# Two-layer hybrid encoder with product-key experts: another schedule of buffers and queues for the down weights of blocks 32 to 55

## The chip, the cores and the metric

The kernel runs on one core of one Trainium2 chip. The metric is the device time of one execution in microseconds (us), as the median of several runs; lower is better. Before the change three runs took 1500.75, 1501.04 and 1506.45 us.

## What is computed

The input is 256 tokens of 1024 floats. Each of two layers has a token mixer (layer 0: dilated attention and pooling, layer 1: a spatial gating unit) and, behind it, a retrieval of experts, which takes most of the time. The change touches only the first half of the retrieval. Cut to that, the reference is:

```python
q = (ht @ w_q).reshape(T, PEER_HEADS, 2, PEER_HALF_DIM)
scores = jnp.einsum('thic,hikc->thik', q, sub_keys)
sv, si = lax.top_k(scores, PEER_TOPK)
...
best, ci = lax.top_k(cand, PEER_TOPK)
expert = (i1 * PEER_N_KEYS + i2)
gate = jax.nn.softmax(best, axis=-1)
...
hid = jax.nn.gelu(jnp.einsum('cd,ckd->ck', xb, w_down[eb]))
return jnp.einsum('ck,ckd->cd', gb * hid, w_up[eb])
```

There are 16384 experts in each layer, and each token uses 128 of them. All data are float32.

## The kernel before

**The work.** The kernel computes 160 of the 256 tokens (the dense ones) against all 16384 experts, in 128 blocks of 128 experts, since those tokens together use most of the experts anyhow; the other 96 tokens get the rows of their own experts by indirect DMA. For each layer there is first the mixer and the queries, then the down stage (the hidden values of all experts), then the up stage (their outputs).

**The down stage.** `down(b)` (line 1292, on TensorE) waits until the 512 KB of down weights of block b have arrived and until a PSUM bank is free, and does eight matmuls of 128x128 by 128x160 (L1042 is the helper `mm`, which all matmuls go through). ScalarE takes the result through GELU into `block_of(b)`, which is the stretch b * 160 to (b + 1) * 160 of each partition of `arena`, the activations' buffer (L877). While TensorE goes through blocks 0 to 72, VectorE does the search for the best experts (scores, candidates, indices). At block 73 (`IDS_AT`) the indices are turned, and from block 76 (`G_FROM`) on the gates of the dense tokens are multiplied in.

**Places for the weights.** `DOWN_RAW` = 8 places are buffers of their own: `raw` 0 to 3 and `w_raw` 0 to 3. For the first blocks there are `EXTRA` = 8 more, 4 KB per partition each, in a part of `arena` that the hidden values of those blocks have not reached yet (`extra`, from `EXTRA_AT` on). So blocks 0 to 31 rotate through 16 places, and from block 32 on the blocks rotate through 8. `down_slot` (line 433) gives the place of a block and `down_arrival` (line 440) the semaphore and value that tell of its arrival.

**Who loads them.** SP (SyncE) issues its loads in the order in which they are written, on one DMA queue (q1 in the trace). Each load waits until the block that had the place before has been used (`w_used`, counted by TensorE). The loop at line 548 loads blocks 16 to 39 in that way, and between blocks 23 and 24 two loads of up weights (`load_up`). Behind the loop SP waits for `idg_done` (the gates of the first 128 tokens) and issues four small copies of gates (L559). From block `MORE_GATES_AT` = 40 to block 79 the loads are shared: SP loads the even blocks (`load_down_even`), and ScalarE the odd ones, on its own queue (q10), from `load_between` (line 944), which stands behind the GELU of the block that had the place:

```python
n = b + DOWN_RAW
if MORE_GATES_AT <= n < ALONE_FROM and n % 2:
    j = n % DOWN_RAW
    nc.scalar.dma_start(down_raw[j], wd_d[l, n]).then_inc(down_arrival(j, l)[0], 16)
```

From block 80 (`ALONE_FROM`) on SP loads all blocks.

**The gathered rows.** GpSimd (POOL) issues one indirect DMA for each of 96 rows of picks of the sparse tokens (`gather`, line 617; L635 in the trace; 128 rows of 4 KB, 512 KB in all), on the software queue q0. At most `IN_FLIGHT` = 5 are under way. The first 53 are also held to a pace: gather q waits until TensorE has used `pace(q)` = q * 71 // 53 blocks. VectorE multiplies the rows with the tokens in the pauses of the search (L1605), which frees their places.

**The ones.** A part of `arena` between the end of block 75 and the scores is filled with ones (`write_ones`, line 884, L890, eleven writes by ScalarE, one behind each GELU from `ONES_FROM` + 4 = 34 on); the gates are multiplied into it from block 76 on.

Of the kernel before, what the change touches and what calls it, by code (L numbers as in the profile page):

```python
# [19 lines left out]
DM = 1024  # L20
# [24 lines left out]
BLOCKS = KEYS  # L45
RAW = 4
# [10 lines left out]
DENSE = SEQ - DENSE_FROM  # L57
# [5 lines left out]
DOWN_RAW = 8  # L63
EXTRA = 8
WIDE = DOWN_RAW + EXTRA
WIDE_TO = 2 * WIDE
ROWS = PICKS + MORE
GATHERS = 2 * ROWS
TGROUPS = DENSE // TOK
POOL_TOK = TOK // 2  # L70
IN_BLOCKS, OUT_BLOCKS, Q_BLOCKS = 16, 8, 16
MIX_BLOCKS = IN_BLOCKS + OUT_BLOCKS + Q_BLOCKS
Q_FROM = IN_BLOCKS + OUT_BLOCKS
UP_FROM = MIX_BLOCKS + BLOCKS
LAYER = UP_FROM + BLOCKS
# [3 lines left out]
PIECES, PIECE_AT = 4, (4, 7, 20, 25)  # L79
EARLY_SCORES_BEFORE, EARLY_HEADS = 10, RH // 2  # L80
SCORE_BANKS = (0, 1, 0, 1, 4, 5, 6, 7)
MORE_AT, MORE_TAKE_AT, MORE_GATES_AT = 26, 34, 40
ALONE_FROM = 80
G_FROM = 76
DOWN_BANKS = (0, 1, 4)
SLOTS = len(DOWN_BANKS)
G_TO = G_FROM + TGROUPS
ONES_FROM, ROWS_AT, ONES = 30, 8, 432

# [7 lines left out]
def dots_after(b):  # L97

    return EARLY + max(0, min(ROWS - EARLY, (b - G_FROM - 1) * (ROWS - EARLY) // 48))

# [11 lines left out]
def row_of(n):  # L112

    if SPARSE_FIRST <= n < EARLY:
        return True, n - SPARSE_FIRST
    if n >= ROWS - MORE_LAST:
        return True, n - PICKS
# [13 lines left out]
def ring_uses():  # L131

    filled, last, uses = [0] * RING, [None] * RING, []
    for n in range(LAYERS * GATHERS):
        q = n % GATHERS
        slot = (q + RING_FIRST) % RING if q < ROWS else (q - ROWS) % UP_RING
        uses.append((slot, filled[slot], last[slot]))
# [41 lines left out]
QT_AT = 9216  # L179
# [5 lines left out]
HN_AT = 30720  # L185
GF_AT = 13312
EXTRA_AT, EXTRA_SOON = 4608, 4
assert EXTRA_AT + EXTRA_SOON * DM <= QT_AT and ONES_FROM + RAW - 2 >= WIDE_TO - 1
assert all(WIDE + DOWN_RAW + k <= (EXTRA_AT + k * DM) // DENSE for k in range(EXTRA))
RING_AT = BLOCKS * DENSE  # L190
SC_AT = (RING_AT, RING_AT - HALVES * KEYS - (24 + RH) * CAND)
EQ_AT = SC_AT[1] + HALVES * KEYS
CD_AT = EQ_AT + 24 * CAND
HT_AT = RING_AT + RING * DM
assert HT_AT + 2 * DM <= BLOCKS * SEQ
# [8 lines left out]
assert HT_AT + DC * DENSE <= BLOCKS * SEQ and UPT_AT + DC * SEQ <= UPT_FREE_AT * DENSE and UPT_AT + DC * SEQ <= PROJ_AT  # L204
assert CD_AT + RH * CAND <= RING_AT and G_FROM * DENSE <= SC_AT[1]
assert BS_AT + GROUPS <= SMALL_FREE_AT * DENSE and GF_AT + DM <= GF_FREE_AT * DENSE
# [7 lines left out]
def build_trunk(nc, x_d, consts_d, gfin_d, tab_d, iota_d, lncount_d, poolm_d, poolw_d,  # L214
                pscale_d, wm_d, ws_d, bs_d, cnorm_d, subk_d, wd_d, wu_d, gff_d, rows_d, up_rows_d, out_d):
    ctx = ExitStack()
    with ctx:
# [100 lines left out]
        row_index = ret[:, IDX_AT:IDX_AT + PICKS].bitcast(U32)  # L318
        more_index = ret[:, IDX_AT + PICKS:IDX_AT + ROWS].bitcast(U32)
        row_hid, more_hid = ret[:, HID_AT:HID_AT + PICKS], ret[:, HID_AT + PICKS:HID_AT + ROWS]  # L320
        both_hid = ret[:, HID_AT:HID_AT + ROWS]
# [51 lines left out]
        extra_full = [sem(f"extra_full{s}") for s in range(EXTRA)]  # L373
# [27 lines left out]
        whi_done, wlo_pool, w_used = sem("whi_done"), sem("wlo_pool"), sem("w_used")  # L401
# [21 lines left out]
                for j in range(slots):  # L423
                    body(i * slots + j, j)

        narrow_from = WIDE_TO // WIDE
        down_fills, mix_fills = narrow_from + (BLOCKS - WIDE_TO) // DOWN_RAW, MIX_BLOCKS // RAW
        fills = mix_fills + down_fills


        down_raw = [raw[:, s, :] for s in range(RAW)] + [w_raw[:, s, :] for s in range(WHI)]

        def down_slot(b):

            j = b % WIDE
            if b < WIDE_TO and j >= DOWN_RAW:
                return extra[j - DOWN_RAW]
            return down_raw[b % DOWN_RAW]

        def down_arrival(b, l):  # L440

            j = b % WIDE
            if b < WIDE_TO and j >= DOWN_RAW:
                return extra_full[j - DOWN_RAW], (l * narrow_from + b // WIDE + 1) * 16
            j, filled = b % DOWN_RAW, b // WIDE if b < WIDE_TO else narrow_from + (b - WIDE_TO) // DOWN_RAW
            if j < RAW:
                return raw_full[j], (l * fills + mix_fills + filled + 1) * 16
            return down_full[j - RAW], (l * down_fills + filled + 1) * 16
# [15 lines left out]
        def _(sp):  # L464
            for l in range(LAYERS):
# [37 lines left out]
                def load_extra(b, k):  # L503
                    sp.dma_start(extra[k], wd_d[l, b]).then_inc(extra_full[k], 16)
# [6 lines left out]
                def load_down(b, j):  # L511
                    row = wd_d[l, bass.ds(b, 1)].rearrange("b p n -> p (b n)")
                    if j < RAW:
                        sp.dma_start(raw[:, j, :], row).then_inc(raw_full[j], 16)
                    else:
                        sp.dma_start(down_raw[j], row).then_inc(down_full[j - RAW], 16)
# [28 lines left out]
                    sp.dma_start(up_pair(p), wu_d[l, bass.ds(q, 1)].rearrange("b p n -> p (b n)")  # L545
                                 ).then_inc(up_full[p], 16)

                for j in range(WIDE + DOWN_RAW):
                    if j == DOWN_RAW:
                        for p in range(UP_EARLY):  # L550
                            load_up(p, p)
                    sp.wait_ge(w_used, l * LAYER + MIX_BLOCKS + j + 1)
                    if DOWN_RAW <= j < WIDE:
                        load_extra(WIDE + j, j - DOWN_RAW)
                    else:
                        load_down(WIDE + j, j % DOWN_RAW)
                sp.wait_ge(idg_done, TILES * l + 1)
                for i in range(PARTS):
                    sp.dma_start(more_gate[i * MORE:(i + 1) * MORE, :],  # L559
# [1345 lines left out]
```

## Time and profile before

| what | value |
|---|---|
| median of three runs | 1501.04 us |
| the profiled execution | 1499.63 us, span from first to last instruction 1497.8 us |
| TensorE granted clock, mean over the span | 0.996 |
| layer 0, down stage until the indices (156 to 322 us) | 166.0 us, TensorE busy 165.7 us, VectorE 143.9, ScalarE 45.3, moved 396 GB/s |
| layer 1, the same (885 to 1056 us) | 171.0 us, TensorE busy 168.3 us, VectorE 145.2, ScalarE 45.8, moved 393 GB/s |

How to read it: the page has the busy time of each engine (PE is TensorE's matmuls, PEld its loads of weights, DVE VectorE, ACT ScalarE, POOL GpSimd), and the trace gives for a stretch what each engine did, what ended its idle time, and how many bytes each DMA queue moved. The changed loads belong to the two stretches in the last two rows of the table. A time such as 243.23 is in us from the start of the span. Layer 1 does in its down stage what layer 0 does.

### The profile page before, as it was taken

How to read it: one execution, taken by the hardware profiler on the slowest of the kernel's cores; microseconds unless marked ns; L12 is line 12 of the kernel's file. 1: busy time of each engine (PE TensorE's matmuls, PEld its weight loads, DVE VectorE, ACT ScalarE, POOL GpSimd, SP SyncE). 2: the span in 40 equal slices, each digit the busy share in tenths (PEclk: the TensorE clock that was granted, in tenths of full speed). 3: DMA queues.
4: the chain of work that ended last, by engine and by line, in shares of the span. 5: the costliest groups of instructions: out<-in, count | busy, mean ns of one | idle time of the engine just before them, and what ended most of it. 6: DMA issues, size and time to landing. Idle time of an engine off the chain costs nothing.

```text
span 1497.8 us, 28995 instructions
## 1 busy us (share of the span) xinstructions
PE 1470.0 (98%) x10604; PEld 1436.4 (96%) x10604; DVE 913.3 (61%) x2981; ACT 488.9 (33%) x1206; POOL 735.3 (49%) x632
## 2 busy tenths in 40 slices
PE   8999999999999999999999999999999999999996
PEld 6889999999999999999988999999999999999996
DVE  1744999748875444354633499995587834444654
ACT  5663323258870000000065532221888400000001
POOL 6577232348885233343467843323688733333540
PEclk9999999999999999999999999999999999999998
DMA  6456999999999999999945679999899999999994
GB/s 224 160 189 216 359 408 407 406 356 341 361 356 412 415 417 416 417 415 417 376 152 199 212 238 408 407 407 399 319 346 361 372 417 416 416 416 417 415 397 182
DMA packets 126273, 522.86 MB, mean 349 GB/s; under 512 B 14800, under 2 KB 15056, under 8 KB 109392
## 3 DMA queue, kind: packets, MB, share of 16 engines
q1 hardware_dynamic: 56752, 240.01, 42.7%
q0 software_dynamic: 55296, 201.35, 33.9%
q10 hardware_dynamic: 14112, 80.04, 13.1%
q8 instruction: 65, 1.06, 0.3%
q14 instruction: 48, 0.39, 0.1%
HBM read 519.22 MB, written 1.05 MB: 347 GB/s over the span
## 4 chain that ended last, share of the span: by engine, by line
PE 85%; DMA 6%; issue 2%; ACT 2%; DVE 2%; POOL 2%; SPq 0%; DVEq 0%; POOLq 0%; ACTq 0%
PE ps L1042 85%; DMA arena<-in_rows,ret 2%; DMA raw<-in_wd 2%; POOL w_lo L614 2%; DMA spare<-in_wu 1%; PE ps L1050 1%; ACT arena L693 0%; SPq L559 0%; ACT w_hi L705 0%; ACT hT_hi L720 0%; DMA xs<-in_x 0%; DVE xs L1814 0%; DMA raw<-in_wm 0%; DVE arena L1605 0%; DVE xs L1778 0%
## 5 line engine op out<-in xcount | busy, mean ns | idle before, releaser
L1042 PE MATMUL ps<-arena,raw 128*128 128x160 f32 (+1 forms) x2688 | 379.2, 300 | 3.0 <-DMA raw<-in_wd 3.0
L1042 PE MATMUL ps<-arena,w_raw 128*128 128x160 f32 (+1 forms) x2688 | 377.4, 299 | 1.1 <-DVE arena L1732 1.1
L635 POOL DMA_INDIRECT arena<-in_up_rows,ret x192 | 206.5, 1076 | 347.3 <-DVE oh_buf L1745 181.7
L1042 PEld LDWEIGHTS ps<-arena,raw 128*128 128x128 f32 x2688 | 369.8, 191 | 3.5 <-DMA raw<-in_wd 3.5
L1042 PEld LDWEIGHTS ps<-arena,w_raw 128*128 128x128 f32 x2688 | 368.2, 190 | 1.5 <-issue 1.5
L635 POOL DMA_INDIRECT arena<-in_rows,ret x192 | 200.9, 1046 | 257.9 <-DMA arena<-in_rows,ret 72.3
L1745 DVE SCALAR_TENSOR_TENSOR oh_buf<-arena,ret,oh_buf 128x1024 f32<-128x1024 f32 x126 | 163.0, 1294 | 171.7 <-DMA arena<-in_up_rows,ret 165.1
L614 POOL TENSOR_TENSOR w_lo<-raw,w_hi 128x1024 fp32r<-128x1024 f32 x80 | 193.9, 2433 | 93.4 <-PE ps L1042 67.3
L1042 PE MATMUL ps<-arena 128*128 128x160 f32 (+5 forms) x1336 | 184.6, 302 | 0.5 <-DMA spare<-in_wu 0.4
L1042 PEld LDWEIGHTS ps<-arena 128*128 128x128 f32 (+2 forms) x1336 | 178.0, 189 | 3.2 <-issue 1.8
L1605 DVE SCALAR_TENSOR_TENSOR arena<-arena,ps 128x1024 f32<-128x1024 f32 x128 | 153.8, 1216 | 4.0 <-DMA arena<-in_rows,ret 4.0
L1745 DVE SCALAR_TENSOR_TENSOR ret<-arena,ret 128x1024 f32<-128x1024 f32 x62 | 79.7, 1285 | 113.5 <-DMA arena<-in_up_rows,ret 109.9
L651 POOL TENSOR_SCALAR oh_buf<-iota,ret 128x128 f32<-128x128 f32 x160 | 126.6, 795 | 26.8 <-issue 12.4
L999 ACT ACTIVATE arena<-ret 32x1024 f32<-32x1024 f32 x6 | 6.3, 1054 | 395.7 <-PE ps L1042 139.1
L877 ACT ACTIVATE arena<-ps 128x160 f32<-128x160 f32 x152 | 46.0, 302 | 243.6 <-PE ps L1042 223.6
L705 ACT ACTIVATE w_hi<-raw 128x1024 fp32r<-128x1024 f32 x80 | 83.5, 1060 | 80.8 <-DMA raw<-in_wm 53.6
L933 ACT ACTIVATE ret<-iota,ret 128x128 f32<-128x128 f32 x320 | 100.8, 386 | 2.6 <-PE ps L1042 2.6
L1671 DVE SCALAR_TENSOR_TENSOR arena<-iota,ret,ps 128x54 f32<-128x54 f32 x512 | 100.3, 269 | 0.0
L1726 DVE TENSOR_TENSOR arena<-arena,ps 128x512 f32<-128x512 f32 x80 | 55.0, 688 | 67.4 <-PE ps L1042 34.5
L1605 DVE SCALAR_TENSOR_TENSOR arena<-arena,spare 128x1024 f32<-128x1024 f32 x64 | 77.5, 1223 | 19.7 <-DMA arena<-in_rows,ret 19.6
L1042 PE MATMUL ps<-oh_buf,ret 128*128 128x128 f32 x640 | 84.4, 275 | 1.1 <-ACT ret L941 1.1
L1042 PE MATMUL ps<-arena,spare 128*128 (+1 forms) x576 | 82.2, 299 | 0.0
(149 smaller groups left out, 1799.8 us busy)
## 6 DMA issues: line engine op xcount, KB each, us to landing
raw<-in_wd SPq DMA_DIRECT2D x92, 512.0 KB
w_raw<-in_wd SPq DMA_DIRECT2D x92, 512.0 KB
raw<-in_wm SPq DMA_DIRECT2D x80, 512.0 KB
low_rows<-in_wu SPq DMA_DIRECT2D x18, 1024.0 KB
arena<-in_wu SPq DMA_DIRECT2D x18, 1024.0 KB
arena<-in_wd SPq DMA_DIRECT2D x32, 512.0 KB, 13.9
raw<-in_wu SPq DMA_DIRECT2D x14, 1024.0 KB
raw<-in_wu ACTq DMA_DIRECT2D x14, 1024.0 KB
```

What stands on the lines that cost most here:

```text
L614: nc.gpsimd.tensor_tensor(w_lo[:, s % WLO, :], raw[:, s, :], whs[:, s].bitcast(F32), ALU.subtract).then_inc(wlo_pool, 1)
L635: nc.gpsimd.indirect_dma_start(ring[s], None, table, bass.IndirectOffsetOnAxis(ap=index, axis=0)).then_inc(row_full[s], 16)
L651: nc.gpsimd.tensor_scalar(oh1g[:, g % 2, k, :], iota[:, :], i1T[:, t:t + 1], gT[:, t:t + 1], ALU.is_equal, ALU.mult).then_inc(oh1_pool, 1)
L705: nc.scalar.activation(whs[:, s], raw[:, s, :], ACT.Copy).then_inc(whi_done, 1)
L877: nc.scalar.activation(block_of(b), down_psum(b % SLOTS), ACT.Gelu_apprx_tanh).then_inc(h_done, 1)
L933: nc.scalar.activation(oh2[:, g % 2, k, :], iota[:, :], ACT.Abs, scale=-1.0, bias=i2T[:, t:t + 1]).then_inc(oh2_far, 1)
L1042: return nc.tensor.matmul(out, lhsT, rhs, start=start, stop=stop, skip_group_check=shared)
L1050: last = nc.tensor.transpose(ps[:, bank + banks[i], o:o + P], src[:, t, c * P:(c + 1) * P], ident[:, :])
L1605: nc.vector.scalar_tensor_tensor(row, row, 1.0, more_rows if more else h_rows, ALU.mult, ALU.mult, accum_out=(more_hid if more else row_hi ...
L1671: step(nc.vector.scalar_tensor_tensor(found[:, (j * 8 + k) % 24, :], places, cif[:, t, n:n + 1], pay[:, h, :], ALU.is_equal, ALU.mult, acc ...
L1726: nc.vector.tensor_tensor(part, part, gates, ALU.mult).then_inc(gmul_done, 1)
L1745: ins = nc.vector.scalar_tensor_tensor(out, row, coef[:, j:j + 1], out, ALU.mult, ALU.add)
```

## The change

Blocks 32 to 55 now rotate through twelve places: the eight of `raw` and `w_raw`, and `extra` 4 to 7, which the hidden values reach only with block 54. SP's loop goes to block 55, each load behind the last user of its place, so that in this stretch the load of a block waits for the block twelve before it instead of eight. The four small copies of gates, and the sharing with ScalarE's queue, begin at block 56. The ones lie partly over `extra` 7, so they are written behind blocks 58 to 68. The rest of the kernel is as it was.

```diff
+MIDDLE, MIDDLE_EXTRA = DOWN_RAW + EXTRA // 2, EXTRA // 2
+MIDDLE_TO = WIDE_TO + 2 * MIDDLE
...
-MORE_AT, MORE_TAKE_AT, MORE_GATES_AT = 26, 34, 40
+MORE_AT, MORE_TAKE_AT, MORE_GATES_AT = 26, 34, MIDDLE_TO
...
-ONES_FROM, ROWS_AT, ONES = 30, 8, 432
+ONES_FROM, ROWS_AT, ONES = 54, 8, 432
...
+        def down_place(b):
+
+            if b < WIDE_TO:
+                return b % WIDE, b // WIDE
+            if b < MIDDLE_TO:
+                j, filled = (b - WIDE_TO) % MIDDLE, WIDE_TO // WIDE + (b - WIDE_TO) // MIDDLE
+                return j if j < DOWN_RAW else j + EXTRA - MIDDLE_EXTRA, filled
+            return b % DOWN_RAW, narrow_from + (b - MIDDLE_TO) // DOWN_RAW
...
-                for j in range(WIDE + DOWN_RAW):
-                    if j == DOWN_RAW:
+                for b in range(WIDE, MIDDLE_TO):
+                    if b == WIDE + DOWN_RAW:
                         for p in range(UP_EARLY):
                             load_up(p, p)
-                    sp.wait_ge(w_used, l * LAYER + MIX_BLOCKS + j + 1)
-                    if DOWN_RAW <= j < WIDE:
-                        load_extra(WIDE + j, j - DOWN_RAW)
+                    j, filled = down_place(b)
+                    last = max(n for n in range(b) if down_place(n)[0] == j)
+                    sp.wait_ge(w_used, l * LAYER + MIX_BLOCKS + last + 1)
+                    if j >= DOWN_RAW:
+                        load_extra(b, j - DOWN_RAW)
                     else:
-                        load_down(WIDE + j, j % DOWN_RAW)
+                        load_down(b, j)
```

`MIDDLE` is 12 and `MIDDLE_TO` 56. The order on SP, from the load of block 24 on, before (`arena` is the `extra` places, `stats` takes the small copies of gates; the loop that begins with the ISA row loads the even blocks, from block 40 on):

```order
L504 DMA arena<-in_wd 128x1024 [waits w_used] x8
L514 DMA raw<-in_wd 128x1024 [waits w_used] x4
L516 DMA w_raw<-in_wd 128x1024 [waits w_used] x4
L559 DMA stats<-ret 32x32 [waits idg_done]
L559 DMA stats<-ret 32x32 x3
L422 UNCONDITIONAL_BRANCH
```

and now, from the same load on (the lines of the changed program are 11 to 13 higher):

```order
L515 DMA arena<-in_wd 128x1024 [waits w_used] x8
L525 DMA raw<-in_wd 128x1024 [waits w_used] x4
L527 DMA w_raw<-in_wd 128x1024 [waits w_used] x4
L515 DMA arena<-in_wd 128x1024 [waits w_used] x4
L525 DMA raw<-in_wd 128x1024 [waits w_used] x4
L527 DMA w_raw<-in_wd 128x1024 [waits w_used] x4
L515 DMA arena<-in_wd 128x1024 [waits w_used] x4
L572 DMA stats<-ret 32x32 [waits idg_done]
```

Sixteen loads have come between block 39 and the small copies: 40 to 43 in `extra` 4 to 7, 44 to 51 in `raw` and `w_raw`, 52 to 55 in `extra` 4 to 7 again. Eight of them, the odd ones, were ScalarE's. On ScalarE, behind the GELU of block 32, before:

```order
L890 ACTIVATE arena<-consts 128x432
L914 ACTIVATE ret<-ret 32x32 x4
L877 ACTIVATE arena<-ps 128x160
L949 DMA raw<-in_wd 128x1024
L890 ACTIVATE arena<-consts 128x432
L877 ACTIVATE arena<-ps 128x160
```

and now, where L890 is the GELU (L877 before) and L927 are the four small copies that stood at L914:

```order
L890 ACTIVATE arena<-ps 128x160 x6
L927 ACTIVATE ret<-ret 32x32 x4
L890 ACTIVATE arena<-ps 128x160 x17
L962 DMA raw<-in_wd 128x1024
L890 ACTIVATE arena<-ps 128x160 x2
L962 DMA raw<-in_wd 128x1024
```

ScalarE's first load of down weights has moved behind the GELU of block 49, from that of block 33, and the writes of ones behind it.

## Rows read from the trace of the kernel before

**Rows 1.** The page: the span; busy us, share of the span and instructions by engine

```profile
span 1497.8 us, 28995 instructions
PE 1470.0 (98%) x10604; PEld 1436.4 (96%) x10604; DVE 913.3 (61%) x2981; ACT 488.9 (33%) x1206; POOL 735.3 (49%) x632
```

**Rows 2.** What TensorE waited for: us in total, times, longest

```profile
PE ps L1050 <- DMA xs<-in_x: 5.7, 1, 5.7
PE ps L1042 <- DMA raw<-in_wd: 3.0, 2, 2.7
...
PE ps L1042 <- ACT ret L941: 1.1, 1, 1.1
```

**Rows 3.** TensorE's timeline, layer 0, blocks 32 to 47: start, us, four blocks a row

```profile
225.38 8.86 PE L1042 MATMUL ps<-arena,raw 128*128 128x160 f32 x64
234.07 8.86 PE L1042 MATMUL ps<-arena,w_raw 128*128 128x160 f32 x64
243.23 8.96 PE L1042 MATMUL ps<-arena,raw 128*128 128x160 f32 x64 [0.31 <-DMA raw<-in_wd]
252.03 8.86 PE L1042 MATMUL ps<-arena,w_raw 128*128 128x160 f32 x64
```

**Rows 4.** TensorE's timeline, layer 1, blocks 32 to 47

```profile
955.74 8.86 PE L1042 MATMUL ps<-arena,raw 128*128 128x160 f32 x64
964.43 8.86 PE L1042 MATMUL ps<-arena,w_raw 128*128 128x160 f32 x64
975.99 10.63 PE L1042 MATMUL ps<-arena,raw 128*128 128x160 f32 x64 [2.70 <-DMA raw<-in_wd]
986.46 8.86 PE L1042 MATMUL ps<-arena,w_raw 128*128 128x160 f32 x64
```

**Rows 5.** The chain that ended last: the load of block 40, from issue to arrival

```profile
227.89 15.30 DMA raw<-in_wd
...
958.26 17.68 DMA raw<-in_wd
```

**Rows 6.** DMA queues, 200 to 230 us: packets, MB, share of the 16 engines

```profile
q0 software_dynamic: 1673, 6.12, 51.3%
q1 hardware_dynamic: 1679, 6.11, 51.1%
```

**Rows 7.** DMA queues, 245 to 275 us

```profile
DMA packets 3374, 12.24 MB, mean 408 GB/s; under 512 B 393, under 2 KB 393, under 8 KB 3370
...
q0 software_dynamic: 1266, 4.59, 38.5%
q1 hardware_dynamic: 1087, 3.92, 32.7%
q10 hardware_dynamic: 1017, 3.69, 30.9%
```

**Rows 8.** DMA queues, 227.89 to 243.19 us

```profile
q1 hardware_dynamic: 777, 2.15, 36.1%
```

**Rows 9.** DMA queues, 958.26 to 975.94 us

```profile
q1 hardware_dynamic: 860, 2.45, 35.6%
```

**Rows 10.** GpSimd's timeline: gathers of layer 0, in brackets the idle time before and its end

```profile
231.98 0.93 POOL L635 DMA_INDIRECT arena<-in_rows,ret  x1 [1.64 <-DMA arena<-in_rows,ret]
235.03 0.93 POOL L635 DMA_INDIRECT arena<-in_rows,ret  x1 [2.12 <-PE ps L1042]
```

**Rows 11.** SP's queue, layer 0: start, us, the four small copies of gates

```profile
209.68 6.62 SPq L559 DMA_DIRECT2D stats<-ret  x4
```

**Rows 12.** ScalarE's timeline, layer 0: a GELU, ScalarE's first load, a write of ones

```profile
229.92 0.30 ACT L877 ACTIVATE arena<-ps 128x160 f32<-128x160 f32 x1 [0.42 <-PE ps L1042]
229.93 0.33 ACTq L949 DMA_DIRECT2D raw<-in_wd  x1
230.31 0.56 ACT L890 ACTIVATE arena<-consts 128x432 f32<-128x432 f32 x1
232.10 0.30 ACT L877 ACTIVATE arena<-ps 128x160 f32<-128x160 f32 x1 [1.22 <-PE ps L1042]
```

More of the change, by code:

```diff
@@ L187 @@
 EXTRA_AT, EXTRA_SOON = 4608, 4
-assert EXTRA_AT + EXTRA_SOON * DM <= QT_AT and ONES_FROM + RAW - 2 >= WIDE_TO - 1
+assert EXTRA_AT + EXTRA_SOON * DM <= QT_AT and ONES_FROM + RAW - 2 >= MIDDLE_TO - 1
 assert all(WIDE + DOWN_RAW + k <= (EXTRA_AT + k * DM) // DENSE for k in range(EXTRA))
+assert all(MIDDLE_TO - EXTRA + k <= (EXTRA_AT + k * DM) // DENSE for k in range(MIDDLE_EXTRA, EXTRA))
+assert MIDDLE_TO % DOWN_RAW == 0
 RING_AT = BLOCKS * DENSE
@@ L424, in blocks @@
                     body(i * slots + j, j)
-        narrow_from = WIDE_TO // WIDE
-        down_fills, mix_fills = narrow_from + (BLOCKS - WIDE_TO) // DOWN_RAW, MIX_BLOCKS // RAW
+        narrow_from = WIDE_TO // WIDE + (MIDDLE_TO - WIDE_TO) // MIDDLE
+        down_fills, mix_fills = narrow_from + (BLOCKS - MIDDLE_TO) // DOWN_RAW, MIX_BLOCKS // RAW
         fills = mix_fills + down_fills
         down_raw = [raw[:, s, :] for s in range(RAW)] + [w_raw[:, s, :] for s in range(WHI)]
+        def down_place(b):
[5 more added lines that the diff above has]
+            return b % DOWN_RAW, narrow_from + (b - MIDDLE_TO) // DOWN_RAW
         def down_slot(b):
[L435 to L438, printed above, removed]
+            j, _ = down_place(b)
+            return extra[j - DOWN_RAW] if j >= DOWN_RAW else down_raw[j]
         def down_arrival(b, l):
[L442 to L445, printed above, removed]
+            j, filled = down_place(b)
+            if j >= DOWN_RAW:
+                per_layer = narrow_from if j - DOWN_RAW >= MIDDLE_EXTRA else WIDE_TO // WIDE
+                return extra_full[j - DOWN_RAW], (l * per_layer + filled + 1) * 16
             if j < RAW:
@@ L546, in load_up @@
                                  ).then_inc(up_full[p], 16)
-                for j in range(WIDE + DOWN_RAW):
-                    if j == DOWN_RAW:
+                for b in range(WIDE, MIDDLE_TO):
+                    if b == WIDE + DOWN_RAW:
                         for p in range(UP_EARLY):
                             load_up(p, p)
-                    sp.wait_ge(w_used, l * LAYER + MIX_BLOCKS + j + 1)
-                    if DOWN_RAW <= j < WIDE:
-                        load_extra(WIDE + j, j - DOWN_RAW)
+                    j, filled = down_place(b)
+                    last = max(n for n in range(b) if down_place(n)[0] == j)
+                    sp.wait_ge(w_used, l * LAYER + MIX_BLOCKS + last + 1)
+                    if j >= DOWN_RAW:
+                        load_extra(b, j - DOWN_RAW)
                     else:
-                        load_down(WIDE + j, j % DOWN_RAW)
+                        load_down(b, j)
                 sp.wait_ge(idg_done, TILES * l + 1)
```

## The prediction

> **What bounds the kernel now.** I read the page first, then TensorE's waits, then its timeline in the two stretches that the change touches, then the bytes of each DMA queue there. TensorE is busy for 1470.0 of 1497.8 us [rows 1]. The largest of its waits is the first load of the inputs, 5.7 us; the down weights come next with 3.0 us in two waits [rows 2]. So any gain must come out of few us, while every us that TensorE waits more is a us of the result.
>
> The timeline tells more than the list of waits. A row of four blocks begins 8.69 us after the one before it (225.38 to 234.07) [rows 3], so a block takes 8.69 / 4 = 2.173 us. In layer 0, block 40 should have begun at 234.07 + 8.69 = 242.76 and began at 243.23, and the next row came 8.80 us later instead of 8.69: 0.47 + 0.11 = 0.58 us lost. In layer 1 it should have begun at 964.43 + 8.69 = 973.12 and began at 975.99, and the next row came 10.47 us later: 2.87 + 1.78 = 4.65 us lost [rows 4]. Together **5.2 us**: that is all that the loads of these blocks cost, and the most that the change can win there.
>
> Why block 40 is late: its load is issued at 227.89, when block 32 has been used, and takes 15.30 us; in layer 1 it takes 17.68 us [rows 5]. The 7 blocks between last 7 x 2.173 = 15.2 us. The load is slow because the queues are full: together they move 408 GB/s [rows 7], and SP's queue has loads in front of it. From issue to arrival q1 moved 2.15 MB in layer 0 and 2.45 MB in layer 1 [rows 8, 9]. A block is 512 KB or 0.524 MB; so (2.15 - 0.52) / 0.524 = 3.1 blocks stood ahead of block 40 in layer 0, and (2.45 - 0.52) / 0.524 = 3.7 in layer 1.
>
> The view of the queues shows how the bandwidth is split. While only q1 (SP's loads) and q0 (the gathers) are active, each gets half: 6.11 and 6.12 MB in 30 us [rows 6], or 0.204 MB/us for q1, **2.57 us per block**. TensorE wants one every 2.173 us, so its lead shrinks. Once ScalarE loads the odd blocks on q10, there are three shares: 4.59, 3.92 and 3.69 MB in 30 us [rows 7]. The weights then get (3.92 + 3.69) / 30 = 0.254 MB/us, a block every 2.07 us, enough for TensorE; but q1 by itself falls to 3.92 / 30 = 0.131 MB/us, **4.01 us per block**.
>
> **The change, part by part.**
>
> *Loads earlier.* With twelve places the loads of blocks 40 to 55 are issued four blocks (8.7 us) earlier than with eight. Block 40 would stand in the queue at 219 instead of 227.89. Its wait, the larger part of the 5.2 us, goes.
>
> *Second queue later.* The eight odd loads 41 to 55 of each layer go from q10 to q1, so the weights keep one share of two for 16 blocks more. What is late next is block 56, the first for which SP has eight places again, and the blocks just before it. I count the blocks that q1 has to land until block 56 is there. At 227.9 there are 3.1 blocks up to block 39, then 40 to 55, then 56: 20.1. ScalarE opens q10 when block 49 has been used, at 242.76 + 10 x 2.173 = 264.5 without any wait. In these 36.6 us q1 moves, at half of the bandwidth, 36.6 x 0.204 = 7.5 MB or 14.2 blocks. That is one end. The other end is that the gathers take less than their half: `pace` lets one go per 71 / 53 = 1.34 blocks, that is per 2.91 us, and the gather at 235.03 was indeed released by TensorE's count [rows 10]. Then q0 moves 0.524 / 2.91 = 0.180 MB/us, and q1 gets 12.24 / 30 - 0.180 = 0.228 MB/us: 8.3 MB, 15.9 blocks, 2.30 us each. So 5.9 or 4.2 blocks are left when q10 opens. At 4.01 us each they need 23.6 or 16.8 us, and block 56 lands at 288.1 or 281.3. It is due at 242.76 + 16 x 2.173 = 277.5: **10.6 or 3.8 us late**.
>
> Layer 1, with 3.7 blocks ahead at 958.26 and the same 36.6 us until 994.9, has 20.7 - 14.2 = 6.5 or 20.7 - 15.9 = 4.8 blocks left, lands block 56 at 1020.9 or 1014.1, and wants it at 973.12 + 34.8 = 1007.9: **13.0 or 6.2 us late**.
>
> One thing softens this. When TensorE waits, ScalarE issues no load for q10, and q1 gets its half back. If that held fully from the due time on, q1 would have moved 13.0 us x 0.131 = 1.70 MB by then and the rest at 0.204 MB/us: of 4.2 and 4.8 blocks (2.20 and 2.52 MB) there remain 0.50 and 0.82 MB, or 2.4 and 4.0 us; of 5.9 and 6.5 blocks 1.39 and 1.71 MB, or 6.8 and 8.4 us.
>
> So the new waits of both layers are 6.4 us (gathers at their pace, softened), 10.0 (at their pace, not softened), 15.2 (half each, softened) or 23.6 (half each, not softened). I take **10.0**, since the row at 235.03 shows the pace reached before the stretch begins, and since the loads that q10 already has keep it busy into the wait. Less the 5.2 us that go: +4.8 us, with ends of +1.2 and +18.4.
>
> *The small copies of gates.* They took SP 6.62 us [rows 11] and now stand ahead of block 56, whose load may only go 11 us after that of block 55 (block 48 used against block 43 used: 5 x 2.173). They fit in between. SP issues them at about 242.76 + 4 x 2.173 = 251.5, and ScalarE wants them at block 76, at 242.76 + 36 x 2.173 = 321: nothing.
>
> *ScalarE.* Eight issues of 0.33 us leave it; eleven writes of 0.56 us move from blocks 34 to 44 to blocks 58 to 68. Around a GELU there is 1.22 us idle in 2.18 us with a write and a load beside it [rows 12], the same company as later. Nothing; were the cover gone, 11 x 0.56 = 6 us per layer would reach TensorE.
>
> **Sum.** +4.8 us on the profiled execution's 1499.63 gives 1504.4; that execution is 1.4 us below the median, so against the median of 1501.04 I forecast **1505.8 us**. What a measurement can tell from no change is about 0.5%, 7.5 us: the forecast lies within it.
>
> **The rivals.**
>
> *The early loads suffice, faster.* If q1 lands a block every 2.17 us in those 36.6 us (16.9 blocks, 3.2 left, 13.0 us), block 56 is on time, and all 5.2 us are won: 1501.0 - 5.2 = 1495.8 us. For it speak that the gathers have their pace at 235.03, and that a share of the weights that did not hang on the number of queues would be the 2.07 us per block of [rows 7]. Against it, q1 alone got 2.57 us [rows 6], and even pace leaves 2.30. It is decided by whether the gathers take less than 0.167 MB/us.
>
> The Trainium skill (DMA: Bandwidth & Descriptors, Rules for kernel authors) says that spreading DMAs over SP, ACT and GpSimd doesn't help bandwidth. By that rule the second queue was worth nothing, and this rival would hold; the total of 408 GB/s agrees with it, the weights' 51% against 64% of the shares does not.
>
> *The gathers keep half, clearly slower.* If they are behind their pace until block 56, the new waits are 15.2 us softened: +10.0, 1511 us. For it: rows 6 show half over 30 us, and the gather at 231.98 was released by an arrival, not by TensorE [rows 10]. Against it: 2.57 us per gather is faster than the pace of 2.91, so they catch up.
>
> *ScalarE is late with the ones or the loads* in blocks 56 to 73, for up to 6 us per layer: 1501 + 12 = 1513 us. The idle time in [rows 12] speaks against it.
>
> **How the numbers follow.** The forecast, +1.2 to +7.5 us, has 0.52; the early loads sufficing (-5.2 to +1.2) 0.22; the gathers keeping half (over +7.5) 0.22; the rest 0.04, half of it ScalarE. Faster by over 0.5% is more than the 5.2 us there are to win: 0.02. Slower by over 0.5%: 0.23. Within: 0.75. The range of 1497 to 1511.5 leaves out the best part of the first rival and the worst part of the second, about 0.1 each.
>
> **What would show it.** In the profile after, the wait at block 40 must be gone in both layers; a wait of TensorE for the down weights must stand between blocks 50 and 58, 3 to 7 us per layer, longer in layer 1; q1 and q0 must have half each, or q1 slightly more, until about 265 us. No wait there: the first rival. Waits of over 7 us per layer, with gathers released by arrivals alone: the second. A wait for ScalarE in blocks 56 to 76: the third. I am wrong altogether if the waits stay at 5.2 us or turn up at block 32 or behind block 80.

## The result and the profile after

The changed kernel takes **1518.23 us** (median of four runs, 1517.07 to 1519.16), the kernel before 1500.89 us on the same chip: a ratio of 1.0116, 95% interval 1.0092 to 1.0141. It is slower by some 17 us, where 1505.8 was forecast and the range ended at 1511.5. The profiled execution took 1518.61 us, 19.0 us more in its span than before [rows 1]:

```profile
span 1516.8 us, 28939 instructions
...
PE 1477.9 (97%) x10604; PEld 1439.4 (95%) x10604; DVE 911.7 (60%) x2981; ACT 488.9 (32%) x1206; POOL 727.7 (48%) x632
```

What TensorE waited for (us in total, times, longest), beside [rows 2], where the down weights had 3.0 us in two waits. They now have 13.5 us in ten, and `arena<-in_wd` are the four places in the activations' buffer:

```profile
PE ps L1055 <- DMA raw<-in_wd: 6.0, 2, 3.6
...
PE ps L1055 <- DMA arena<-in_wd: 5.4, 6, 1.5
...
PE ps L1055 <- DMA w_raw<-in_wd: 2.1, 2, 1.1
PE ps L1055 <- issue: 1.3, 1, 1.3
```

The timeline says where. Layer 0, from block 40 on (start, us; x16 is one block; in brackets the idle time before and what ended it), beside [rows 3]:

```profile
242.67 7.29 PE L1055 MATMUL ps<-arena 128*128 128x160 f32 x48
251.02 2.44 PE L1055 MATMUL ps<-arena 128*128 128x160 f32 x16 [1.07 <-DMA arena<-in_wd]
253.58 10.12 PE L1055 MATMUL ps<-arena,raw 128*128 128x160 f32 x64
...
267.34 6.97 PE L1055 MATMUL ps<-arena,w_raw 128*128 128x160 f32 x48 [1.08 <-DMA w_raw<-in_wd]
274.61 2.44 PE L1055 MATMUL ps<-arena 128*128 128x160 f32 x16 [0.29 <-DMA arena<-in_wd]
278.28 2.44 PE L1055 MATMUL ps<-arena 128*128 128x160 f32 x16 [1.23 <-DMA arena<-in_wd]
281.70 4.94 PE L1055 MATMUL ps<-arena 128*128 128x160 f32 x32 [0.98 <-DMA arena<-in_wd]
289.13 10.64 PE L1055 MATMUL ps<-arena,raw 128*128 128x160 f32 x64 [2.49 <-DMA raw<-in_wd]
```

and layer 1, beside [rows 4] (the wait put down to "issue" is one for block 52, of whose arrival the trace lacks records):

```profile
983.83 8.86 PE L1055 MATMUL ps<-arena 128*128 128x160 f32 x64
...
1007.78 5.00 PE L1055 MATMUL ps<-arena,w_raw 128*128 128x160 f32 x32 [1.07 <-DMA w_raw<-in_wd]
1014.03 2.44 PE L1055 MATMUL ps<-arena 128*128 128x160 f32 x16 [1.25 <-issue]
1016.79 2.44 PE L1055 MATMUL ps<-arena 128*128 128x160 f32 x16 [0.31 <-DMA arena<-in_wd]
1020.71 5.00 PE L1055 MATMUL ps<-arena 128*128 128x160 f32 x32 [1.48 <-DMA arena<-in_wd]
1029.26 11.58 PE L1055 MATMUL ps<-arena,raw 128*128 128x160 f32 x64 [3.55 <-DMA raw<-in_wd]
```

Read the starts, not only the brackets: a row that begins late and shows no idle time, as the one at 253.58, holds smaller waits of its own. Block 40 is on time in both layers. In layer 0, TensorE is 2.2 us late at block 44 against 2.173 us a block, 8.6 at block 54, 11.7 at block 56 and 13.5 from block 58 on. In layer 1 it is 0.5 late at block 48, 6.5 at 54, 10.7 at 56 and 13.4 from block 58 on. So the two stretches lose 13.48 + 13.39 = 26.87 us where they lost 5.23, or 21.6 us more. About 2.6 us come back further on, where waits of before are gone, 1.1 us for ScalarE [rows 2] and 1.1 us for VectorE among them. That leaves the 19.0 us of the spans.

What is lost behind block 56, 1.8 us in layer 0 and 2.7 in layer 1, is no wait: the weights of blocks 57 and 58 are there before TensorE is done with the block ahead. It is TensorE's clock. Around the longest wait of each layer the granted clock (PEclk in the view, behind the five engines' busy times) falls from 1.00 to 0.50, or from 2.4 to 1.2 GHz, in layer 0 from 290.5 to 293.9 us and in layer 1 from 1027.8 to 1034.6:

```profile
core 0: us, PE busy (x) PEld busy (x) DVE busy (x) ACT busy (x) POOL busy (x), PEclk, DMA share, GB/s
290.50:293.90 3.40, 3.40 (x15) 3.40 (x15) 3.40 (x17) 0.75 (x2) 0.64 (x1) 0.50 0.50 170
1027.80:1034.60 6.80, 5.34 (x20) 5.35 (x21) 6.80 (x49) 0.68 (x2) 0.04 (x1) 0.50 0.42 156
```

So of the 26.9 us, 4.5 are a slower TensorE and 22.4 waits for weights. The kernel before had this once: from 977.1 to 980.5 us, behind its wait of 2.70 us, the clock was 0.51, and that is the 1.78 us by which the row after block 40 came late in layer 1 [rows 4].

The queues (packets, MB, share of the 16 engines) from 227 to 264 us, beside [rows 6], and from 265 to 289 us, where ScalarE's q10 is open, beside [rows 7]:

```profile
q1 hardware_dynamic: 2177, 7.90, 53.6%
q0 software_dynamic: 1979, 7.18, 48.6%
```

```profile
DMA packets 2630, 8.88 MB, mean 370 GB/s; under 512 B 472, under 2 KB 472, under 8 KB 2627
...
q1 hardware_dynamic: 1199, 3.65, 39.0%
q0 software_dynamic: 935, 3.37, 37.4%
q10 hardware_dynamic: 493, 1.82, 21.1%
```

The last line is the odd one. While TensorE waits longest, the DMA engines move 370 GB/s, not 408: on the mean they are no longer full. The reason is in when the engines land their parts. A load counts as arrived when all 16 engines have landed theirs. From the landing records of layer 0 (us; some blocks lack a few of the 16):

```
block  first  last but one   last   TensorE starts  would start unhindered
40     235.6      238.1     242.4       242.67          242.67
48     255.8      258.6     263.8       263.82          260.05
52     263.5      267.5     274.6       274.61          268.74
54     267.6      270.8     281.7       281.70          273.09
56     271.6      277.2     289.1       289.13          277.43
```

From block 48 on, each start of TensorE is the last landing. **Fifteen engines had block 56 there at 277.2 us, in time; one brought it 11.9 us later.** (Two of the block's 16 landings are not on record; the packets further down show one engine alone still at work on it.) In layer 1 it is 1021.2 against 1029.2 us. Before the change the same gap was at most 3.4 us in blocks 40 to 56. Of the gap in layer 0, 3 us were there at block 24 already, ahead of the changed loads. It is the queue q1 that is behind on that engine, not all that the engine does: block 57, which ScalarE loads on q10, had landed on all 16 engines at 277.8 us, 11.3 us ahead of block 56.

The packets of q1 that begin between 282.7 and 285.7 us show what that one engine did (start, ns; bytes; ns). They come one by one, at the spacing of a single engine; but for one closing packet of 4 bytes at 282.75, the others have nothing of q1 in that time:

```
282728  4096 159
...
283349  4096 159
283660     4   9
283821   128  13
283986   128  13
284150     4   9
...
285463   128  13
285628     4   9
285640  4096 159
```

The packet of 4 bytes at 283.66 ends block 55. Then come the small copies of gates, 8 packets of 128 bytes and 4 of 4 bytes, of 9 to 13 ns each, but one per 0.165 us: that is the 0.159 us of one 4 KB packet and a little more, so I read it as each letting a 4 KB packet of another queue go first. They take 1.98 us, and only then block 56 begins on this engine. Its 8 packets end with one of 4 bytes at 288.63, so they take 0.37 us each, and the landing is recorded 0.46 us behind it. The Trainium skill (DMA: Bandwidth & Descriptors, Queues, rings and completion order) says that an engine goes round the queues that have work for it, a packet at a time; The 0.31 us from one 4 KB packet of q1 to the next, which is two packets of 0.159 us, and the 0.165 us for a packet of 128 bytes agree with that, if one other queue has work there; the trace does not number the engines, so the other queue's packets cannot be told apart.

### The profile page after: what moved, and what is told of

Same layout as the page of the kernel before. It is cut to its first block, busy times and chain, and to the rows that moved or that the text cites. A ratio compares the mean times of both kernels' runs of the same rounds, so it can differ in the third digit from the quotient of the medians.

```text
span 1516.8 us, 28939 instructions
## 1 busy us (share of the span) xinstructions
PE 1477.9 (97%) x10604; PEld 1439.4 (95%) x10604; DVE 911.7 (60%) x2981; ACT 488.9 (32%) x1206; POOL 727.7 (48%) x632
## 4 chain that ended last, share of the span: by engine, by line
PE 86%; DMA 8%; ACT 2%; POOL 2%; DVE 1%; issue 1%; DVEq 0%; SPq 0%; POOLq 0%; ACTq 0%
PE ps L1055 85%; DMA w_raw<-in_wd 3%; DMA raw<-in_wd 3%; POOL w_lo L627 2%; DMA spare<-in_wu 1%; PE ps L1063 1%; ACT arena L706 0%; ACT w_hi L718 0%; DMA xs<-in_x 0%; ACT hT_hi L733 0%; DMA raw<-in_wm 0%; DVE xs L1827 0%; DVE xs L1791 0%; ACT arena L777 0%; DVE arena L1437 0%
## 5 line engine op out<-in xcount | busy, mean ns | idle before, releaser
L1055 PE MATMUL ps<-arena,raw 128*128 128x160 f32 (+1 forms) x2560 | 365.2, 302 | 6.5 <-DMA raw<-in_wd 6.0
L1055 PE MATMUL ps<-arena,w_raw 128*128 128x160 f32 (+1 forms) x2560 | 361.2, 300 | 2.8 <-DMA w_raw<-in_wd 2.1
L1055 PEld LDWEIGHTS ps<-arena,raw 128*128 128x128 f32 x2560 | 355.0, 192 | 8.2 <-DMA raw<-in_wd 8.2
L1055 PEld LDWEIGHTS ps<-arena,w_raw 128*128 128x128 f32 x2560 | 350.8, 190 | 4.8 <-DMA w_raw<-in_wd 4.1
L648 POOL DMA_INDIRECT arena<-in_rows,ret x192 | 193.3, 1007 | 262.4 <-PE ps L1055 116.7
L1055 PE MATMUL ps<-arena 128*128 128x160 f32 (+5 forms) x1592 | 222.5, 302 | 7.2 <-DMA arena<-in_wd 5.4
L1055 PEld LDWEIGHTS ps<-arena 128*128 128x128 f32 (+2 forms) x1592 | 213.2, 189 | 12.3 <-DMA arena<-in_wd 8.0
L890 ACT ACTIVATE arena<-ps 128x160 f32<-128x160 f32 x152 | 46.0, 302 | 265.3 <-PE ps L1055 248.9
L1055 PE MATMUL ps<-arena,operand_rows 128*128 (+1 forms) x576 | 81.2, 299 | 0.0
```

The costliest lines, as they stand in the source:

```text
L648: nc.gpsimd.indirect_dma_start(ring[s], None, table, bass.IndirectOffsetOnAxis(ap=index, axis=0)).then_inc(row_full[s], 16)
L890: nc.scalar.activation(block_of(b), down_psum(b % SLOTS), ACT.Gelu_apprx_tanh).then_inc(h_done, 1)
L1055: return nc.tensor.matmul(out, lhsT, rhs, start=start, stop=stop, skip_group_check=shared)
```

## The experiments

Ratios are to the kernel before, in runs on the same chip; the changed kernel itself stands at 1.0116.

**Twelve places, second queue from block 41.** ScalarE loads the odd blocks from 41 on again, with the places of the change.

```diff
+SHARED_FROM = 40
...
+                    if b >= SHARED_FROM and b % 2:
+                        continue
...
+                    n = b + MIDDLE
+                    if SHARED_FROM <= n < MIDDLE_TO and n % 2:
+                        nc.scalar.dma_start(down_slot(n), wd_d[l, n]).then_inc(down_arrival(n, l)[0], 16)
```

> Twelve places as in the change, but ScalarE's queue loads the odd blocks from block 40 on, twelve blocks ahead. Theory L (TensorE waits for the last of the 16 DMA engines; each queue with work takes an equal share there, so opening a second queue behind a long backlog of SP's queue slows that backlog from 2.55 to 3.9 us a block): the opening only moves to block 29, where some seven to nine blocks stand in SP's queue, so TensorE still waits 6 to 12 us a layer, now around blocks 36 to 46, and none at block 56: 1505 to 1518 us. Rival M (it is the mean share of the weights that counts, and the late second queue took it away): two shares of three are enough, no wait over 1 us: 1495 to 1498 us. Rival P (the places in the activations' buffer cost by themselves): the waits stay at blocks 49 to 57: 1515 us or more.

1499.76 us, ratio 0.9989 (0.9973 to 1.0006). No wait is left at block 56; layer 0 loses 3.7 us at blocks 38 to 40 and layer 1 loses 4.0:

```profile
240.29 2.44 PE L1061 MATMUL ps<-arena,w_raw 128*128 128x160 f32 x16 [0.19 <-DMA w_raw<-in_wd]
243.98 2.44 PE L1061 MATMUL ps<-arena,w_raw 128*128 128x160 f32 x16 [1.25 <-DMA w_raw<-in_wd]
247.82 8.96 PE L1061 MATMUL ps<-arena 128*128 128x160 f32 x64 [1.40 <-DMA arena<-in_wd]
```

As before the change, the wait stands just ahead of the first block that the second queue loads. Its size was below the 6 to 12 us a layer of theory L, and there was none of the gain of rival M.

**Eight places, second queue from block 56.** The places of before, SP alone up to block 55.

```diff
-MORE_AT, MORE_TAKE_AT, MORE_GATES_AT = 26, 34, 40
+MORE_AT, MORE_TAKE_AT, MORE_GATES_AT = 26, 34, 56
...
+                for b in range(WIDE + WIDE + DOWN_RAW, MORE_GATES_AT):
+                    load_down_again(b, b % DOWN_RAW)
```

> Eight places from block 32 on as before the change, but SP alone loads up to block 55 and ScalarE's queue opens at block 56. Theory L: the waits begin at block 40, 0.38 us a block, some 6 us by block 56, and then the opening costs as much as in the change: 13 to 17 us a layer, 1518 to 1526 us. Rival M: the same sign, 4 to 8 us a layer, 1505 to 1512 us. Rival P: with no place in the activations' buffer there is nothing new to wait for, 1500 to 1504 us.

1517.28 us, ratio 1.0119 (1.0093 to 1.0144): the loss of the whole change, with eight places, and a little under the 1518 to 1526 us of theory L. Layer 0 loses 11.1 us, layer 1 12.7, from block 46 on, with the longest wait at block 56:

```profile
279.11 5.00 PE L1044 MATMUL ps<-arena,w_raw 128*128 128x160 f32 x32 [1.44 <-DMA w_raw<-in_wd]
287.68 8.96 PE L1044 MATMUL ps<-arena,raw 128*128 128x160 f32 x64 [3.57 <-DMA raw<-in_wd]
```

So the twelve places cost nothing that can be told from noise, and with the queue from block 41 they gave nothing; the moment of the second queue does all of it. In layer 0 the clock stayed at 1.00 here, behind a wait of 3.57 us, where in the changed kernel it fell behind one of 2.49: the length of the wait alone does not decide it.

**The ones later.** The kernel before with `ONES_FROM` 54.

```diff
-ONES_FROM, ROWS_AT, ONES = 30, 8, 432
+ONES_FROM, ROWS_AT, ONES = 54, 8, 432
```

> The kernel before with the ones written behind blocks 58 to 68. All theories: no change, 1499 to 1503 us. If ScalarE's writes were part of the loss: over 1505 us.

1502.89 us, ratio 1.0008 (0.9993 to 1.0024): nothing. Its profile also shows how far one execution can be from another: at blocks 37 to 42 it loses 7.7 us in layer 0 and 1.0 in layer 1, where the kernel before lost 0.6 and 4.7. What a single profile says of one layer has to be taken with that in mind.

**No second queue at all.** The changed kernel, with SP loading every block up to 127.

```diff
-ALONE_FROM = 80
+ALONE_FROM = MORE_GATES_AT
...
-                blocks(sp, load_down_even, MORE_GATES_AT, ALONE_FROM, DOWN_RAW)
```

> The change without any second queue for the down weights: SP alone loads blocks 56 to 79 too. Theory L: the same waits as in the change up to block 51 (5.3 us in layer 0, 2.6 us in layer 1), no jump at block 56, and from there 0.38 us a block up to about block 72, so some 13 us in layer 0 and 10 us in layer 1, spread out: 1511 to 1518 us. Rival M (the second queue is what the weights lack): without it the waits go on with no help, more than in the change: 1522 us or more.

1506.22 us, ratio 1.0033 (1.002 to 1.0047), faster than with the second queue and than theory L had it (13 and 10 us a layer). Each layer loses 6.7 us, 4.9 and 4.8 of them by block 56, and block 56 itself brings no jump:

```profile
276.57 6.79 PE L1054 MATMUL ps<-arena 128*128 128x160 f32 x48 [0.17 <-DMA arena<-in_wd]
283.19 9.34 PE L1054 MATMUL ps<-arena,raw 128*128 128x160 f32 x64
292.64 9.40 PE L1054 MATMUL ps<-arena,w_raw 128*128 128x160 f32 x64
```

Opening a second queue behind an engine that is late takes from the loads that TensorE waits for: without it, 12 us of the 17 are gone. The small copies of gates stand ahead of block 56 here too, and no wait follows them. The rival that wanted the second queue to help block 56 falls.

**The early up weights later, in the changed kernel.** Two loads of up weights, 2 MB, stand on SP's queue between blocks 23 and 24, though nobody needs them before block 128. They go behind block 95.

```diff
-UP_EARLY = 2
+UP_EARLY, UP_EARLY_AT = 2, 96
...
-                    if b == WIDE + DOWN_RAW:
-                        for p in range(UP_EARLY):
-                            load_up(p, p)
...
-                blocks(sp, load_down_again, ALONE_FROM, BLOCKS, DOWN_RAW)
+                blocks(sp, load_down_again, ALONE_FROM, UP_EARLY_AT, DOWN_RAW)
+                for p in range(UP_EARLY):
+                    load_up(p, p)
+                blocks(sp, load_down_again, UP_EARLY_AT, BLOCKS, DOWN_RAW)
```

> The changed kernel, with SP's two early loads of up weights (2 MB, as much as four blocks of down weights) taken from between blocks 23 and 24 and put behind block 95. Theory B (block 56 is late because of what SP's queue has in front when the second queue opens; on the last engine a block of it then costs some 3.8 us): four blocks less are 4 x 3.8 = 15 us, more than the 11 to 13 us lost there, so at most 2 us a layer are lost, and the run takes 1495 to 1501 us. Rival S (one DMA engine is slow whatever stands in the queue): the loss stays at 8 us a layer or more, 1512 to 1519 us. Rival G (what leaves SP's queue is taken by the gathers, which stay at half): the loss falls by less than half, 1508 to 1514 us.

1502.27 us, ratio 1.0017 (0.9999 to 1.0034): 15 us of the 17 are back. Layer 1 loses 0.7 us, as theory B has it; layer 0 still loses 9.0, which it does not:

```profile
273.72 2.44 PE L1055 MATMUL ps<-arena 128*128 128x160 f32 x16 [1.20 <-DMA arena<-in_wd]
277.25 2.44 PE L1055 MATMUL ps<-arena 128*128 128x160 f32 x16 [1.09 <-DMA arena<-in_wd]
282.62 11.94 PE L1055 MATMUL ps<-arena,raw 128*128 128x160 f32 x64 [2.92 <-DMA raw<-in_wd]
```

There again one engine is behind: block 55 lands at 266.2 us on the last but one and at 277.2 on the last. The lead that the others won by the move is of no use to TensorE. Of the 9.0 us, 3.1 come behind block 56, with the clock at 0.50 from 281.9 to 288.7 us.

**The same in the kernel before.**

> The kernel before, with the same two loads put behind block 95. Theory B: the wait at block 40 (0.6 and 4.7 us) is SP's queue too; with 2 MB less in it block 40 lands about 10 us earlier, so nothing is lost there, and the run takes 1494 to 1498 us. Rival S: the wait stays within 1 us of what it was, 1500 to 1502 us. Rival C (the two loads collide with something new behind block 95): a new wait behind block 96, 1501 us or more.

**1491.98 us, ratio 0.9951 (0.9933 to 0.997)**: faster than both kernels, by 0.5% of the kernel before. No wait for down weights is left; block 40 lands at 237.9 us and begins on time:

```profile
234.82 8.86 PE L1042 MATMUL ps<-arena,w_raw 128*128 128x160 f32 x64
243.52 8.86 PE L1042 MATMUL ps<-arena,raw 128*128 128x160 f32 x64
252.21 8.86 PE L1042 MATMUL ps<-arena,w_raw 128*128 128x160 f32 x64
```

The time is below the 1494 to 1498 us expected, since the waits further on for ScalarE and VectorE (1.1 us each) go too.

**The same with twelve places and the second queue from block 41.**

> Twelve places with the second queue from block 41 on, as in the run with twelve places and the queue from block 41, and the two loads of up weights behind block 95. Theory B: the 3.7 and 4.0 us lost at blocks 38 to 41 there go; no wait over 1 us for down weights, 1493 to 1497 us. Rival S: they stay within 1.5 us, 1498 to 1501 us.

1492.53 us, ratio 0.9955 (0.9937 to 0.9972), just under the range expected, and no wait for down weights. As fast as eight places: once the queue is short enough, the places of the change buy nothing. The moment of the second queue still counts: with twelve places and the queue from block 56 it was 1502.27 us.

**Two gathers in flight.** The changed kernel with `IN_FLIGHT` 2 for 5.

```diff
-RING, IN_FLIGHT, RING_FIRST = 10, 5, 2
+RING, IN_FLIGHT, RING_FIRST = 10, 2, 2
```

> The changed kernel with at most two gathers under way in place of five. Theory B with half shares (each active queue gets its share of an engine while it has packets there): with two gathers q0 is empty part of the time, its share falls below 45 % between 227 and 264 us and SP's queue lands a block in less than 2.4 us, so the loss at block 56 falls to 2 to 7 us a layer, 1503 to 1511 us, unless VectorE then waits for rows. Rival S: the last engine stays behind, 8 us a layer or more, 1513 to 1519 us. Rival V (VectorE gets its rows too late): waits of TensorE for VectorE or GpSimd of over 3 us a layer, whatever block 56 does.

1620.37 us, ratio 1.0778 (1.0733 to 1.0823). VectorE gets its rows too late, and TensorE waits for VectorE, as rival V had it, only far more:

```profile
PE ps L1335 <- DVE ret L1702: 36.2, 2, 19.3
...
DVE arena L1618 <- DMA arena<-in_rows,ret: 101.4, 50, 5.9
```

The changed kernel has no wait of the first kind, and 5.6 us of the second.

q0's share between 227 and 264 us falls to 39.9%, no load of down weights is late, and the gap between the last two engines is at most 2.2 us in blocks 36 to 71. But TensorE itself runs some 11 us later there in layer 0 and asks for less, so this does not part theory B from rival S.

**More instructions on SP, on ScalarE, on TensorE.** Three tries at why one engine lags. The trace shows instruction packets on two queues of their own: q8, 16 KB every 17 us in this stage, taking 1.0 to 1.1 us beside other packets; q14, 8 KB, 0.33 us. In the run with the up weights later, while a packet of q8 ran from 284.97 to 285.90 us, the packet of q1 on the lagging engine took 492 ns instead of 159, and one of q10 482, when no other packet of data took over 0.2 us. So I added waits that are already satisfied.

```diff
+                    for _ in range(SP_MORE):
+                        sp.wait_ge(consts_loaded, 16)
                     sp.wait_ge(w_used, l * LAYER + MIX_BLOCKS + last + 1)
```

> The changed kernel with 64 waits that are already satisfied in front of each of SP's 40 loads of blocks 16 to 55: 2560 more instructions a layer, 164 KB, or twenty instruction packets of 8 KB at 0.32 us. Theory F (the engine on which the loads land last is the one that also fetches instructions): if SP's come over that engine too, it loses 6.4 us a layer; the last landing of block 52 falls 6 to 13 us further behind the last but one than its 7.1 us in layer 0, TensorE waits 8 to 20 us more a layer, and the run takes 1530 to 1558 us. Rival N (the lag has another cause): more instruction packets in the trace, but a lag as before, 1515 to 1521 us. If SP's instructions bring no packets on the queues seen so far, the run tells nothing on either.

1521.72 us, ratio 1.0134 (1.0108 to 1.016). It settles nothing: there were 15 packets of q14 between 160 and 265 us for 5, but the waits made SP itself late, which issues a block only every 2.8 us from block 40 to 48 (237.75 and 260.12), so all 16 engines were late together (264.9 and 265.5 us for block 48).

```diff
+                    if ACT_MORE_FROM <= b < MIDDLE_TO:
+                        for _ in range(ACT_MORE):
+                            act.wait_ge(consts_loaded, 16)
```

> The changed kernel with 48 satisfied waits behind each GELU of blocks 16 to 55 on ScalarE: 1920 more instructions a layer, 123 KB, fifteen packets of 8 KB, and 48 x 17 ns = 0.8 us of ScalarE a block, of 1.2 us that were idle. Theory F: 4.8 us a layer of the engine that fetches instructions, last landing of block 52 some 5 to 10 us further behind, 1525 to 1550 us. Rival N: 1515 to 1521 us, lag as before. Rival A (ScalarE itself becomes late with the GELUs): waits of TensorE for ScalarE of over 3 us.

1515.98 us, ratio 1.0101 (1.0077 to 1.0125): the time says rival N. The landings say more. Block 56, all records (us):

```
layer 0, changed kernel         ... 275.2  275.5  277.2  289.1
layer 0, more on ScalarE        ... 281.5  281.8  282.1  288.8  289.1
layer 1, changed kernel         ... 1021.1 1021.1 1021.2 1029.2
layer 1, more on ScalarE        ... 1019.7 1020.3 1020.4 1026.6 1030.5
```

A second engine has fallen behind beside the first, by 6 us, with 11 packets of q14 in place of 5 between 160 and 265 us. TensorE waits for the latest, so a second one at the same height costs nothing. Theory F missed the time because it took both to be one engine. That the instructions put the second one behind is suggested by both layers of this one profile, not shown: six more packets of 0.33 us are 2.0 us, and which engine took them the trace does not tell.

```diff
+                        if PE_MORE_FROM <= b < MIDDLE_TO:
+                            for _ in range(PE_MORE):
+                                pe.wait_ge(consts_loaded, 16)
                         last = mm(out, block_in[:, c * P:(c + 1) * P], hT[:, c, :], c == 0, c == DC - 1)
```

> The changed kernel with two satisfied waits in front of each of the eight matmuls of blocks 8 to 55 on TensorE: 768 more instructions a layer, 49 KB, three instruction packets of 16 KB more (nine in place of six between 160 and 265 us). With ScalarE's instructions a second engine fell behind beside the first. Theory F2 (TensorE's instruction packets are what puts the last engine behind): that one engine alone falls further back; last minus last but one at block 48 grows from 5.2 and 2.1 us (layers 0 and 1) by some 2 to 5 us, at block 56 from 11.9 and 8.0 us by some 3 to 8 us, and the run takes 1522 to 1540 us, if TensorE's own pace stays at 2.17 us a block. Rival N2 (the last engine lags for another reason): both gaps within 2 us of what they were, or another engine beside it. Rival P (the waits slow TensorE itself): blocks 8 to 55 take over 2.3 us each without any wait for weights; then the queues have less to do and the gaps shrink.

1517.94 us, ratio 1.0107 (1.0089 to 1.0125). TensorE kept 2.17 us a block, and q8 had 8 packets for 6:

```profile
q8 instruction: 8, 0.13, 0.5%
```

But the gap did not grow: 2.5 and 1.7 us at block 48 (5.2 and 2.1 before), 8.4 and 6.7 at block 56 (11.9 and 8.0). Theory F2 is not borne out; two packets of 1 us are less than what the gap varies by from run to run. **Which of its loads first puts the one engine behind stays open.** The Trainium skill (Runtime: NRT & Kernel Launch, Instruction fetch mechanics) says that each sequencer fetches its instructions over a DMA queue of its own in blocks of 16 KiB; the 16 KB packets of q8 agree, the 8 KB packets of q14 do not.

**The gates later.** The small copies of gates go from ahead of block 56 to behind block 70.

```diff
+                blocks(sp, load_down_even, MORE_GATES_AT, GATES_AT, DOWN_RAW)
                 sp.wait_ge(idg_done, TILES * l + 1)
...
-                blocks(sp, load_down_even, MORE_GATES_AT, ALONE_FROM, DOWN_RAW)
+                blocks(sp, load_down_even, GATES_AT, ALONE_FROM, DOWN_RAW)
```

> The changed kernel with the small copies of gates on SP's queue behind the load of block 70 instead of between the loads of blocks 55 and 56. Theory T (each small packet waits a turn behind a 4 KB packet of another queue: on the last engine the copies took from 283.66 to 285.64 us, 2.0 us, right ahead of block 56): block 56 lands 2 us earlier in each layer, 1513 to 1516 us. Rival Z (they fill gaps): 1517 to 1519 us. Rival W (the waits only move to blocks behind 70 or to VectorE and ScalarE, which want the gates): as before, with a wait at another place.

1510.62 us, ratio 1.007 (1.0051 to 1.0089). That is 7 us back, more than the 2 to 5 that theory T had; rivals Z and W fall. The lateness added from block 54 to 56 falls from 3.1 and 4.2 us (layers 0 and 1) to 2.0 in both, and what followed at blocks 57 and 58, 1.8 and 2.7 us, to 0.1, since the clock stays at 1.00 in both layers. The wait for block 56 itself, beside 2.49 us:

```profile
284.93 8.96 PE L1056 MATMUL ps<-arena,raw 128*128 128x160 f32 x64 [1.37 <-DMA raw<-in_wd]
```

Between the two profiles the loss of both layers falls by 9.7 us: 3.2 at blocks 54 to 56, 4.3 by the clock, and 2.2 ahead of the moved copies, nearly all in blocks 41 to 54 of layer 0, where this run's gap was smaller. So not all of the gain is theirs, and that the clock stayed up because the waits got shorter is argued, not shown.

## Why the prediction was wrong

*The old wait goes: right.* Block 40 begins on time in both layers. But 1.78 of the 5.2 us that I put down to the loads were TensorE's half clock behind the wait.

*What is late next: right in place, with more ahead of it.* The largest wait stands at block 56 in both layers, but TensorE lost time from block 41 on in layer 0 and from block 47 on in layer 1, where I had named blocks 50 to 58.

***The size of the new waits: the step that failed.*** I took 10.0 us, "gathers at their pace, not softened"; the two layers lost 13.5 and 13.4 us, 22.4 us of it in waits for weights and 4.5 by the fall of TensorE's clock, a term that my sum did not have. Of my four values, the one I left as the far end, half each and not softened, comes nearest: 23.6 us. The pace as such was met: of 17 gathers from 232 to 288 us ten were released by TensorE's count, six by VectorE and one by an arrival. And q1 got 7.90 MB in 37 us, 0.214 MB/us, between my 0.204 and 0.228. Fifteen engines even did better than I forecast: they had block 56 in time in layer 0 (277.2 against 277.4 us) and 2.6 us late in layer 1 (1021.2 against 1018.6), where I had 3.8 and 6.2. But I priced a load by what the 16 engines do on the mean, and it arrives when the last has done its part. On that one the gathers and ScalarE's loads queue up as well, so it gives q1 no more than a half until q10 opens and less behind that while q10 has work. From block 48 to 56 its landings are (289.1 - 263.8) / 8 = 3.2 us apart, while those of the last but one are (277.2 - 258.6) / 8 = 2.3 apart. That only the mean eases when TensorE waits is also why nothing was softened for the one that counts; the fall to 370 GB/s shows the others idle. That the second queue and the backlog of q1 decide is shown by the runs without a second queue and with the up weights later; that the lagging engine keeps the other queues' packets waiting too is read from its packets and landings, not tried by itself, and why one engine lags at all stays open.

*The small copies: wrong.* I gave them nothing, since SP has time for them. It had; the queue of the late engine had not, and with them moved the kernel takes 1510.6 us, not all of which is theirs.

*ScalarE: right.* Written later, the ones change nothing (ratio 1.0008), and there is no wait for ScalarE in blocks 56 to 76.

*The rivals.* The early loads do not suffice: the run without a second queue comes closest to that and still loses 6.7 us a layer. That spreading loads over queues doesn't help bandwidth, as the Trainium skill has it (DMA: Bandwidth & Descriptors, Rules for kernel authors), agrees with the total: 409 GB/s from 227 to 264 us on two queues, 408 on three [rows 7]. It is the share of the weights, and the moment at which a queue opens, that moved the time by 17 us. The gathers keeping half came nearest in size, and I gave it 0.22 with softening that did not come; but that was luck, as its sign, gathers released by arrivals alone, is not there: one of 17 was.

*The range* left out my own worst end, +18.4, as the tail of a rival; the result, +17, lay there. I forecast no give-back of 2.6 us either.

## What to carry to other kernels

A load is as late as the slowest of the engines that share it, so where queues are full, price it by the last landing, not by the mean bytes of its queue; the spread of the landings of one load, before the change, is a first sign of how far apart the two are (here at most 3.4 us, and 11.9 once the backlog had grown). On a backlog, a second queue takes turns from the loads that are waited for: open it before the backlog grows, or take something out of the queue. Moving two loads that nobody needed for another 100 blocks won 0.5% and made the places indifferent (1491.98 us with eight, 1492.53 with twelve); the moment of the second queue still made 10 us.

## What the runs showed of the hardware

- A packet of 4 or 128 bytes, with 9 to 13 ns of work of its own, took 0.165 us of its queue on the late engine; one of 4 KB took 0.31.
- A load counted as landed with the last of its 16 parts, up to 11.9 us behind the one before it. The Trainium skill (DMA: Bandwidth & Descriptors, Why a DMA increments its semaphore by 16 and not by 1) says that the engines finish independently and that only the full count means that all data have landed; the starts of TensorE, 0.04 us behind the last landing, agree.
- Already satisfied waits on TensorE, 51 ns each, 16 in a block, cost its matmuls nothing: 2.17 us a block as before.
- Instructions are traffic on queues of their own: packets of 16 KB on q8, 1.0 to 1.1 us each, and of 8 KB on q14, 0.33 us. With 1920 more instructions on ScalarE a layer there were 11 packets of q14 for 5 between 160 and 265 us.
- TensorE's granted clock fell to 0.50 (1.2 GHz) for 3.4 and 6.8 us around waits of 2.49 and 3.55 us, at a price of 1.8 and 2.7 us; behind another wait of 3.57 us, in the run with eight places, it stayed at 1.00.
